# The opening of a two-block kernel: order of the first loads, and scale and shift on two engines

### What does this kernel compute?

```python
def first_block(x, c, ctx, c_ctx, w_mod, b_mod, norm1_g, w_in, ...):
    s_lat = jax.nn.silu(c)
    s_ctx = jax.nn.silu(c_ctx)
    m_lat = jnp.split((s_lat @ w_mod[l] + b_mod[l])[:, None, :], 6, axis=-1)
    m_ctx = jnp.split(s_ctx @ w_mod[l] + b_mod[l], 6, axis=-1)
    h_lat = modulate(rmsnorm(x_lat, norm1_g[l]), m_lat[0], m_lat[1])
    h_ctx = modulate(rmsnorm(x_ctx, norm1_g[l]), m_ctx[0], m_ctx[1])
    ...   # token mixers on h @ w_in: window attention, gated delta rule, differential attention, Fourier mix
    ...   # then expert_choice_ffn over 16 experts

def modulate(h, shift, scale):
    return h * (1 + scale) + shift

def fourier_mix(u, w):
    uf = u.astype(F32).reshape(B, T, GROUP_HEADS, FT_DIM)
    y = jnp.fft.fft2(uf, axes=(1, 3), norm='ortho').real.reshape(B, T, GROUP_W)
    return (y @ w.astype(F32)).astype(u.dtype)
```

### Which lines change?

The identity alone is asked for before context and x, with a semaphore of its own; the rest of `const1` is asked for by ScalarE after it has copied out the last pair of modulation rows. TensorE's first modulation matmuls wait for no constant, and its first transposes wait for the identity. The scaling and shifting of h3 is split: even feature tiles on VectorE, odd ones on ScalarE, with a signal after each tile, and the first group of projection matmuls waits tile by tile. The products of the Fourier weights (4 matmuls, and the 2 copies after them) are made later, at the head of `fourier`.

```diff
@@ TensorE
-            pe.wait_ge(consts_loaded, 16)
             pe.wait_ge(svec_ready, 1)
             mod_pair(0, 0)
             mod_pair(0, 1)
+            pe.wait_ge(ident_loaded, 16)
             mod_turn(0, 0)
...
-            pe.wait_ge(ftw_loaded, 16)
-            for k in range(2):
-                o = banks.new(("ftw", k))
-                pe.wait_ge(*banks.free(("ftw", k)))
-                mm(o[:, 0:256], K("bd_cos"), ft_w[:, k, :], start=True, stop=True)
-                last = mm(o[:, 256:512], K("bd_sin"), ft_w[:, k, :], start=True, stop=True)
-                last.then_inc(banks.when_full(("ftw", k)), 1)
-
-            pe.wait_ge(h_ready, 1)
-            pe.wait_ge(wab_loaded, 16)
@@ in project, for each k
+                            if ci == 0 and f == 0:
+                                pe.wait_ge(h_ready[k % 2], k // 2 + 1)
@@ before the matmuls of "ab" and of "gc"
+                    pe.wait_ge(wab_loaded, 16)
+                    pe.wait_ge(consts_loaded, 16)
@@ in fourier: the removed "ftw" block, first
@@ ScalarE
-            act.dma_start(cst, A["const1"]).then_inc(consts_loaded, 16)
+            act.dma_start(ident, A["const1"][:, 0:P]).then_inc(ident_loaded, 16)
             for t in range(NT):
                 act.dma_start(ctx_in[:, t, :], A["ctx"][t]).then_inc(ctx_loaded, 16)
...
             for p in range(2, 4):
                 mod_out(0, p, p)
-            for k in range(2):
-                copy_out(("ftw", k), ft_wc[:, k, :, :], lambda o: o.rearrange("p (i n) -> p i n", i=2))
+            act.dma_start(cst[:, P:CONST1.width], A["const1"][:, P:CONST1.width]).then_inc(consts_loaded, 16)
+            act.wait_ge(scale_ready, 1)
+            for t in range(4):
+                for g in range(2):
+                    act.wait_ge(*banks.read_out(("xT", t, g)))
+            for k in range(1, KT, 2):
+                for m in range(2):
+                    sl = h3[:, k, S * (1 - m):S * (2 - m)]
+                    act.activation(sl, sl, ACT.Identity, scale=scale_fm[:, m, k:k + 1], bias=mfm[:, 0, m, k:k + 1]).then_inc(act_step, 1)
+                    act.wait_ge(act_step, act_steps())
+                act.sem_inc(h_ready[1], 1)
@@ VectorE
+            dve.sem_inc(scale_ready, 1)
...
-            for k in range(KT):
+            for k in range(0, KT, 2):
                 for m in range(2):
                     sl = h3[:, k, S * (1 - m):S * (2 - m)]
                     V.tensor_scalar(sl, sl, scale_fm[:, m, k:k + 1], mfm[:, 0, m, k:k + 1], ALU.mult, ALU.add).then_inc(dve_step, 1)
                     dve.wait_ge(dve_step, dve_steps())
-            dve.sem_inc(h_ready, 1)
+                dve.sem_inc(h_ready[0], 1)
```

More of the change, by code:

```diff
@@ L215, in build @@
         consts_loaded = sem("consts_loaded")
+        ident_loaded = sem("ident_loaded")
         xn_ready = sem("xn_ready")
@@ L218, in build @@
         ftw_loaded = sem("ftw_loaded")
-        h_ready = sem("h_ready")
+        scale_ready = sem("scale_ready")
+        h_ready = [sem(f"h_{w}_ready") for w in ("even", "odd")]
         wab_loaded = sem("wab_loaded")
@@ L1190, in fourier @@
             def fourier():
+                pe.wait_ge(ftw_loaded, 16)
+                for k in range(2):
+                    o = banks.new(("ftw", k))
+                    pe.wait_ge(*banks.free(("ftw", k)))
+                    mm(o[:, 0:256], K("bd_cos"), ft_w[:, k, :], start=True, stop=True)
+                    last = mm(o[:, 256:512], K("bd_sin"), ft_w[:, k, :], start=True, stop=True)
+                    last.then_inc(banks.when_full(("ftw", k)), 1)
                 for f in range(2):
@@ L1667, in _ @@
             act.wait_ge(*banks.full(("modT", 0, 3)))
+            for k in range(2):
+                copy_out(("ftw", k), ft_wc[:, k, :, :], lambda o: o.rearrange("p (i n) -> p i n", i=2))
             for f in range(2):
```

### What does the profiler show before the change?

One profiled execution on the slowest core, in us unless ns is written; L12 is line 12 of the kernel. 1 busy time (PEld: TensorE's weight loads), 2 busy tenths in 40 slices (PEclk: granted clock), 3 DMA queues, 4 the chain that ended last, 5 costly groups with the idle time before them and its releaser, 6 DMA issues.

```text
span 2397.4 us, 28391 instructions
## 1 busy us (share of the span) xinstructions
PE 1964.6 (82%) x11110; PEld 1128.0 (47%) x11110; DVE 538.8 (22%) x1112; ACT 332.7 (14%) x604; POOL 110.0 (5%) x115
## 2 busy tenths in 40 slices
PE   4999999976767676767676676699999599999996
PEld 2677777864222222222222222388788444444442
DVE  2325466523000000000000000243341411111112
ACT  2022232001000000000000000221530111111111
POOL 0003221100000000000000000000100000000000
PEclk8999998976777776666666767799999699999999
DMA  7213443416999999999999999534334599999995
GB/s 315 71 53 141 176 163 120 177 41 280 423 422 422 422 422 422 422 422 422 422 422 422 422 422 422 222 126 144 124 123 170 219 407 421 422 422 422 422 421 233
DMA packets 102600, 729.03 MB, mean 304 GB/s; under 512 B 11424, under 2 KB 11904, under 8 KB 16000
## 3 DMA queue, kind: packets, MB, share of 16 engines
q1 hardware_dynamic: 98928, 714.94, 73.1%
q10 hardware_dynamic: 3600, 13.08, 1.5%
HBM read 726.88 MB, written 1.10 MB: 304 GB/s over the span
## 4 chain that ended last, share of the span: by engine, by line
PE 67%; DMA 21%; DVE 6%; issue 3%; ACT 2%; POOL 0%; DVEq 0%; ACTq 0%; SPq 0%; POOLq 0%
DMA ring<-in_w_down 18%; PE psum L701 8%; PE psum L488 8%; PE psum L835 7%; PE psum L476 5%; PE psum L734 4%; PE psum L1133 3%; PE psum L515 3%; PE psum L711 2%; PE psum L682 2%; DMA ring<-in_moe_w 2%; PE psum L1065 2%; PE psum L1396 2%; PE psum L1050 2%; PE psum L1124 2%
## 5 line engine op out<-in xcount | busy, mean ns | idle before, releaser
L488 PE MATMUL psum<-ring,main 128*32 128x512 f32 x2048 | 279.7, 695 | 87.5 <-ACT main L562 35.0
L507 PE MATMUL psum<-ring,main 128*32 128x512 f32 x1024 | 172.9, 794 | 83.8 <-DMA ring<-in_w_down 71.3
L701 PE MATMUL psum<-ring,main 128*64 128x512 f32 x1024 | 226.5, 594 | 2.2 <-DMA ring<-in_moe_w 1.2
L488 PEld LDWEIGHTS psum<-ring,main 128*32 128x32 f32 x2048 | 64.6, 122 | 284.0 <-issue 181.1
L835 PE MATMUL psum<-main,ring 128*128 128x256 f32 x768 | 170.0, 381 | 0.0
L835 PEld LDWEIGHTS psum<-main,ring 128*128 128x128 f32 x768 | 146.5, 191 | 21.9 <-issue 0.5
L701 PEld LDWEIGHTS psum<-ring,main 128*64 128x64 f32 x1024 | 72.5, 137 | 151.2 <-issue 149.8
L476 PE MATMUL psum<-main 128*128 128x32 f32 x512 | 112.5, 402 | 33.8 <-DVE main L540 33.8
L476 PEld LDWEIGHTS psum<-main 128*128 128x128 f32 x512 | 110.4, 332 | 57.5 <-DVE main L540 57.5
L547 DVE TENSOR_TENSOR main<-main,psum 128x512 f32<-128x512 f32 x16 | 11.0, 688 | 529.8 <-ACT main L565 529.8
L507 PEld LDWEIGHTS psum<-ring,main 128*32 128x32 f32 x1024 | 30.5, 133 | 209.5 <-DMA ring<-in_w_down 144.4
(11 more groups left out here) (401 smaller groups left out, 2271.4 us busy)
## 6 DMA issues: line engine op xcount, KB each, us to landing
ring<-in_moe_w SPq DMA_DIRECT2D x192, 1024.0 KB, 17.0
ring<-in_w_gate SPq DMA_DIRECT2D x128, 1024.0 KB, 26.5
ring<-in_w_up SPq DMA_DIRECT2D x128, 1024.0 KB, 26.0
ring<-in_w_down SPq DMA_DIRECT2D x128, 1024.0 KB, 20.5
ring<-in_w_mod SPq DMA_DIRECT2D x48, 1024.0 KB, 6.9
ring<-in_w_in SPq DMA_DIRECT2D x36, 1024.0 KB, 4.8
ring<-in_w_out SPq DMA_DIRECT2D x8, 1024.0 KB, 5.6
ring<-in_w_rnn_out SPq DMA_DIRECT2D x8, 640.0 KB, 4.0
```

Source lines behind the costliest of these rows:

```text
L488: last = mm(psum[32 * j:32 * j + 32, b, :], xg1[:, k, :], slot(n % SLOTS)[:, 512 * j:512 * j + 512], start=k == 0, stop=k == KT - 1)
L507: last = mm(psum[q:q + 32, BANK_Y, :], hidT[:, P * (f % 4) + 32 * (f // 4):P * (f % 4) + 32 * (f // 4) + 32], w[:, r, 512 * g:512 * g + 51 ...
L701: last = nc.tensor.matmul(psum[CAP2 * u:CAP2 * u + CAP2, b, :], xg2[:, 4 * h + k, CAP2 * u:CAP2 * u + CAP2], w[u][:, k, :], start=h == 0 a ...
```

### How long did it take before?

| | before |
|---|---|
| time, median of 3 runs | 2399.05 us (2395.05 to 2401.86) |
| the profiled execution | 2399.59 us, span 2397.4 us, granted clock 0.843 |
| TensorE matmul busy | 1964.6 us (82% of the span) |
| VectorE / ScalarE / GpSimd busy | 538.8 / 332.7 / 110.0 us |
| HBM read over the span | 726.88 MB, 304 GB/s in the mean |
| DMA rate in the first slices of 60 us | 315, 71, 53, 141, 176, 163, 120, 177, 41, 280 GB/s, then mostly 420 to 423 |
| size of one load of w_mod or w_in | 1024 KB |

### Did it help?

New time over old: 0.9959, so close to no change.

| | before | changed |
|---|---|---|
| time, median of 5 runs | 2397.42 us (2394.98 to 2401.86) | 2388.15 us (2387.53 to 2390.70) |
| the profiled execution, its span | 2399.59 us, 2397.4 us | 2387.53 us, 2385.4 us |
| ratio | | 0.9959, 95% interval 0.9947 to 0.9972 |

The account below looks back on a forecast made before the run. Up to the first projection the kernel was taken as bound by DMA, then by one serial chain. The terms 11.5 + 6 + 1 - 1.5 - 1.5 = 15.5 us gave 2399 - 15.5 = 2383.5 us, range 2376 to 2391.

Parts of the forecast that it names:

- Tile by tile: At scale and shift: split by tile, the projection starts about 1 us after the scales, not 7.3 us; gain 6 us.
- The loads: In the opening: x near 18 us, last pair of modulation products near 30 us and not 41.78; 11.5 us in the sum.
- The part of the forecast on bytes: DMA in the opening: moving 2.36 MB frees 5.6 us, so w_mod's last chunks land near 29.5 us, not near 35.
- Warmer first matmuls of the projection: At the projection's start, where the clock was 0.57: a shorter idle gap may give 1 us back.
- The colder modulation products: Modulation matmuls in the opening: named as a counter-effect, running colder, with no size of its own.
- Constants beside w_in: Constants now load beside w_in's first chunks: a loss of 1 to 2 us, 1.5 in the sum.
- The Fourier products: Four products moved later onto TensorE's path: at most 0.38 us each, a loss of 1.5 us.

### Why was the prediction right in its direction and off in size?

**What made the kernel faster.** Two things, each shown by a run with the other left out; the runs of the experiments are compared with 2398.24 us, the median of 17 runs of the kernel before beside them, against which the whole change is 10.1 us. The larger is that the projection no longer waits for all of scale and shift: with that part alone the kernel took 2391.56 us, 6.7 us less than the 2398.24 us of before. The smaller is that the 2.36 MB of constants no longer stand before context and x: with the loads alone it took 2394.82 us, 3.4 us less (interval 1.4 to 7.7). In that run's trace the projection started 3.7 us sooner, and 1.7 us of it were left behind the moved Fourier products. The parts add up to the whole, 10.1 us, as closely as these intervals can tell; by the 5 runs of each kernel in the table of the result it is 9.3 us.

**Tile by tile: forecast 6 us, right.** VectorE worked 7.17 us on scale and shift before TensorE could begin; now TensorE begins after the first tile. Of the 11.0 us by which the projection starts sooner, 5.0 came with the last modulation products and 6.0 from this. The prediction spoke of the split over engines and tiles as one; a run that kept all operations on VectorE and only signalled after each tile took 2388.27 us against 2388.15, and the same kernel with one signal after all tiles took 2394.82, 6.6 us more. VectorE makes a tile in about 1.0 us (0.86 of work and 0.16 to the next), nearly as fast as TensorE uses one (8 tiles in 6.8 us, the step from 51.32 to 58.14 us between the first two results).

**The loads: forecast 11.5 us, measured 5.0; this is the step that failed.** The prediction had x land near 18 us and the transposes fit under the loads, so that the last modulation products would start near 30 us. x landed at 24.8 and they started at 36.7 us. The part of the forecast on bytes held: the DMA engines fell idle just under 30 us and not near 35. But the same change let the first modulation products start at 7.8 and not at 15.4 us, as they no longer wait for constants. They freed the ring's slots (the buffers of the weight chunks) sooner, so chunks five to eight of w_mod were asked for while x was still in its queue: the last of the eight requests went out by 19.8 us, not 24.9. From 18 to 21 us these chunks took two of every three bytes, and that pushed x back. Asking for the fifth chunk only after x brought x to 19.8 us, the projection from 42.7 to 38.6 us and the kernel to 2384.33 us, 13.9 us under before. With the last products at 36.7 and not at 30 us, 6.7 us of the forecast were missing, and this brings back 4.1 of them; the rest of the forecast, x at 18 us with all of w_mod by 29.5, was not reached in any run. With x at 19.8 us the transposes did fit under the loads, as forecast, but the last chunk of w_mod then came at 33.5 us.

**Warmer first matmuls of the projection: forecast 1 us back, measured 0.5.** The first result came 11.5 us sooner, the start of the projection 11.0: 8.63 us from start to result and not 9.16. Two other executions with the same idle time of 2.5 us before the projection needed 8.90 and 10.20 us (one engine with a signal per tile, and x ahead of the fifth chunk), so 0.5 us holds for this pair of traces only. The colder modulation products that the prediction named without a price cost nothing seen: in the changed kernel 16 of them took 1.93 us from 17.02 us, at a granted clock of 0.50, while x was still loading.

**Constants beside w_in: forecast a loss of 1 to 2 us, 1.5 in the sum, measured none.** The waits of TensorE in the first 60 us of the changed kernel (engine, line, what it waited for: us in total, times, longest us) hold none for w_in:

```profile
PE psum L1052 <- ACT main L1536: 9.3, 2, 9.0
PE psum L1067 <- ACT main L1552: 7.8, 1, 7.8
PE psum L1067 <- DMA ring<-in_w_mod: 4.5, 2, 2.6
PE psum L1127 <- DVEq L1995: 2.5, 1, 2.5
PE psum L1052 <- DVE ring L1966: 0.5, 1, 0.5
```

**The Fourier products: forecast 1.5 us, measured 1.7.** These 4 matmuls, which the change makes later, ran before in the time in which TensorE waited for scale and shift, and now stand on its path from 183.39 to 185.12 us.

**Not forecast: 1.7 us of clock, in this pair of traces.** During and after the 64 products of 128x16 TensorE ran longer at half its clock than before: 15.57 and not 13.90 us from the last copy ahead of them to the first behind. With the loads alone it was 13.91 us, with the split alone 15.55, with all tiles on VectorE 15.58, with x ahead of the fifth chunk 17.19. Whether the change has a part in this, and why the clock comes back later, stays open.

**To the end.** 11.5 - 1.7 - 1.7 = 8.1 us at 200 us, and 9.3 us in the medians (interval 6.7 to 12.7). The 2388.15 us lie in the forecast range of 2376 to 2391 though the largest term, the loads, was over twice too large: that 1.5 us charged for the constants did not come made up for a part of it, and this was luck. The 12.0 us between the two profiled spans contain more: between 200 and 440 us the granted clock was 0.96 before and 0.99 in the changed kernel. But the run with tiles on one engine had 0.96 there too, reached the first expert stage 4.9 us after the changed kernel, and ended with the same time, 2388.27 us. So that difference is not counted for the change, and the 1.2 us between 8.1 and 9.3 lie inside the spread of the runs of before (2394.98 to 2401.86).

### What carries over to other kernels?

Taking a wait away from an engine that frees buffers also moves the requests for the next loads: before crediting a transfer with an earlier arrival, list what will be asked for sooner by the same change and shares its bandwidth, and hold that back if it is needed later. Where a consumer needs its input piece by piece, signal each piece first and add a second engine only if the first is slower than the consumer; here the signals carried 6.6 us and the second engine nothing measurable. Small work moved out of a startup's critical order can stop being free: it had run in an engine's waiting time.

### What did the runs show of the hardware that was not expected?

The two queues did not share the DMA engines by bytes: with both busy from 18 to 21 us they moved 119 and 118 packets, but 0.84 and 0.42 MB, so the queue with 8 KB rows got twice the rate of the one with 4 KB rows. And TensorE's clock fell to 0.50 (1.2 GHz) in 85 to 90 us of the changed kernel while the engine was busy for all of 5.00 us: it had been running matmuls of 128x16, 263 ns each in the median, from 78.6 to 87.8 us. The clock fell around these products in all six profiled executions, and the stretch around them took from 13.90 to 17.19 us.
